# Moving a norm's gain and PSUM copy, two output products, and the order of a software pipeline in a hybrid decoder block

## The chip, the cores and the metric

The kernel runs on all 8 cores of one Trainium2 chip. Each core computes 2048 of the 16384 tokens (half a sequence of one of four batches), and no core talks to another. The metric is the device time of the slowest core, in microseconds. In the traces the engines are PE (TensorE: matmuls, and transposes as matmuls with an identity), PEld (its weight loads), DVE (VectorE), ACT (ScalarE), POOL (GpSimd) and SP (SyncE, which only issues DMAs here). Each engine executes its own instructions in order.

## The reference

```
h = rms_norm(x, norm_mix_g)
proj = h @ w_in                                  # 1024 -> 7*1024
gb, gc, xa, za, u, v, zb = split(proj)
a = gb * causal_dwconv3(gc * xa) * silu(za)
b = gelu(u) * (tril(W_s) @ LayerNorm(gelu(v)) + b_s) * silu(zb)
x = x + concat([a, b]) @ w_out                   # 2048 -> 1024
h = rms_norm(x, norm_x_g);  m = rms_norm(mem, norm_mem_g)
x = x + (softmax(h @ w_q @ k.T / 16) @ v) @ w_xo # 4 heads, 256 memory rows, k, v = m @ w_kv
out = rms_norm(x, norm_final_g)
```

rms_norm(x, g) is x * rsqrt(mean(x*x) + 1e-6) * g over 1024 channels.

## The kernel before

The program is written as a list of operations with keys that they read and write; each engine gets its own in the order in which they were written, and a wait is put where an operation needs what another engine's operation wrote or still reads. P.barrier makes the next operation of every engine but PE wait for the last one that every engine was given before.

**First part.** norm_T_tile takes 128 tokens: SP loads them, ACT squares and sums a row (L329), POOL makes the inverse root (L331, L334), DVE scales the row to bf16 (L336), PE transposes it in eight pieces into one PSUM bank (L340), and evac, which is written one tile later, multiplies by the gain while it copies the bank to hT (L346). After four such tiles (a group of 512 tokens) the first block column of w_in is multiplied for that group (main_mm, L381), and the next group follows. The remaining columns of w_in then run over all four groups: conv branch, z branch, and last the "v" and "u" columns of the spatial gating. A v step (v_step) is a generator of four pieces: product and Gelu; transposes (L406) and row statistics, which POOL turns into a scale; ACT's normalisation (L428); the spatial product (L434) and DVE's two instructions on it (L437, L442). At the end three v steps are still active and advance() finishes them.

**Second part.** Behind the barrier, POOL issues the two halves of w_xo (L661; both write the place of hT, so the second waits for the first), SP loads gfin and x. For each of 16 tiles of 128 tokens, tile_gen has seven steps:

- 1: product with w_out (32 matmuls, L688), residual add (DVE, L692), Square (ACT, L697), rstd (POOL, L666 and L669), scaled row (DVE, L700).
- 2: transposes of that row (L705), gain and copy (DVE, L708).
- 3: q (64 small matmuls, L715), two copies (ACT, L720).
- 4: scores (16 matmuls, L727), two exponentials (ACT, L731).
- 5: product with the values (L737) and row sums (L742), reciprocal and two multiplies (DVE, L745, L748).
- 6: transposes (L755), copy (ACT, L758).
- 7: product with w_xo (16 matmuls, L764), add (DVE, L768), Square (ACT, L773), rstd (POOL), final scale (DVE, L777), store (SP, L780).

Three tiles are in flight, each with two PSUM banks of its own. One turn of the loop over n writes the steps of three tiles in the order of a table, tile and step:

```
((n, 1), (n - 1, 3), (n - 2, 6), (n, 2), (n - 1, 4), (n - 2, 7), (n - 1, 5))
```

## Time and profile before

| | |
|---|---|
| median of the runs | 873.43 us (873.24 to 873.61) |
| the profiled execution | 871.1 us, span of its slowest core 869.6 us |
| spans of the 8 cores | 854.1 to 869.6 us |
| PE busy | 742.0 us, 85% of the span |
| DVE, ACT, POOL busy | 353.6, 255.6, 160.8 us |
| the chain that ended last | PE 74%, DVE 10%, issue 5%, DMA 4%, POOL 3%, ACT 2% |

The profile shows the slowest core, 5. The first part ends near 531 us and the second begins there. The chain that ended last is followed back from the last instruction, at each step to what released it; "issue" is time in which an engine waited for nothing that the profile shows. A line is named by its number in the kernel before; PEclk is the granted TensorE clock as a share of 2.4 GHz.

### The profile page before, as it was taken

The page shows a single profiled execution, that of the slowest core. Times are in us where ns is not written, and L with a number is a line of the kernel's source. Part 1 is how long each engine was busy: PE and PEld are TensorE (multiplying, and loading weights), DVE is VectorE, ACT ScalarE, POOL GpSimd, SP SyncE. Part 2 cuts the span into 40 slices and gives each one's busy share as a digit, 9 for nine tenths or more (in the row PEclk, how much of TensorE's full clock was granted, in tenths as well). Part 3 has the DMA queues.
Part 4 walks back from the last instruction along what each step waited for, and adds up shares of the span by engine and source line. Part 5 has one row for each costly group of instructions (what it writes and reads, how often), then busy time and mean ns, then how long its engine had stood idle before and what let it go on. Part 6 is the DMA issues. An engine that isn't in the chain of part 4 may idle for free.

```text
span 869.6 us, 14649 instructions; the slowest of 8 cores (854.1 to 869.6 us)
## 1 busy us (share of the span) xinstructions
PE 742.0 (85%) x5000; PEld 401.5 (46%) x5000; DVE 353.6 (41%) x759; ACT 255.6 (29%) x494; POOL 160.8 (18%) x307
## 2 busy tenths in 40 slices
PE   0666798999899999999999995699998889999983
PEld 0333345444444443444454542455566555555561
DVE  0566324254455344003666663223433433333332
ACT  2322111212111111335666662122223322222231
POOL 2431210001102111112555541101000000100000
PEclk9967798999999999999999997799999999999997
DMA  9996342223748532941422304301221111111201
GB/s 212 189 206 148 25 48 25 21 29 37 100 59 113 69 35 27 136 47 13 49 28 26 38 2 126 69 2 49 75 72 49 50 49 50 49 50 49 92 31 48
DMA packets 75624, 56.34 MB, mean 65 GB/s; under 512 B 60448, under 2 KB 64544, under 8 KB 75552
## 3 DMA queue, kind: packets, MB, share of 16 engines
q0 software_dynamic: 67056, 27.60, 27.1%
q1 hardware_dynamic: 8496, 27.82, 9.7%
q8 instruction: 41, 0.67, 0.3%
q14 instruction: 31, 0.25, 0.1%
HBM read 74.61 MB, written 8.39 MB: 95 GB/s over the span
## 4 chain that ended last, share of the span: by engine, by line
PE 74%; DVE 10%; issue 5%; DMA 4%; POOL 3%; ACT 2%; SPq 1%; DVEq 0%; POOLq 0%; ACTq 0%
PE ps L381 40%; PE ps L688 12%; PE ps L764 7%; PE ps L715 6%; DVE sb_regB L480 2%; PE ps L727 2%; DVE sb_regB L484 2%; DMA sb_regA<-w_xo 2%; PE ps L737 2%; DMA sb_mixT<-x 2%; DVE sb_regB L700 1%; PE ps L705 1%; POOL sb_regB L669 1%; PE ps L434 1%; PE ps L517 1%
## 5 line engine op out<-in xcount | busy, mean ns | idle before, releaser
L381 PE MATMUL ps<-sb_regA,sb_regB 128*128 128x512 bf16 x1792 | 406.7, 385 | 20.6 <-DVE sb_regB L484 10.4
L381 PEld LDWEIGHTS ps<-sb_regA,sb_regB 128*128 128x128 bf16 x1792 | 172.9, 98 | 231.7 <-issue 37.3
L688 PE MATMUL ps<-sb_wout,sb_mixT 128*128 128x512 bf16 x512 | 117.5, 389 | 0.0
L371 POOL DMA_DIRECT2D sb_regB<-w_in x56 | 51.4, 920 | 255.4 <-PE ps L381 247.5
L688 PEld LDWEIGHTS ps<-sb_wout,sb_mixT 128*128 128x128 bf16 x512 | 50.0, 100 | 60.1 <-issue 6.0
L450 ACT ACTIVATE sb_regB<-ps 128x512 bf16<-128x512 f32 x32 | 19.1, 597 | 167.3 <-PE ps L381 167.3
L458 DVE TENSOR_TENSOR sb_regB<-ps,sb_regB 128x512 bf16<-128x512 f32 x32 | 22.1, 690 | 105.6 <-PE ps L381 105.5
L764 PE MATMUL ps<-sb_regA,sb_regB 128*128 128x512 bf16 x256 | 62.7, 401 | 1.6 <-ACT sb_regB L758 1.6
L697 ACT ACTIVATE sb_regB<-sb_regB 128x1024 bf16<-128x1024 f32 x16 | 16.9, 1058 | 153.6 <-DVE sb_regB L692 153.6
L428 ACT ACTIVATE sb_regB<-psT,sb_regB 128x128 bf16<-128x128 bf16 x128 | 48.3, 459 | 44.4 <-POOL sb_regB L423 44.4
L715 PEld LDWEIGHTS ps<-sb_regB 128*128 128x128 bf16 x1024 | 58.4, 98 | 3.5
L715 PE MATMUL ps<-sb_regB 128*128 128x128 bf16 x1024 | 59.8, 219 | 0.0
L666 POOL TENSOR_SCALAR sb_regB<-sb_regB 128x1 f32<-128x1 f32 x32 | 6.1, 190 | 289.0 <-ACT sb_regB L697 146.2
L500 DVE TENSOR_TENSOR sb_mixT<-sb_mixT,sb_regB 128x512 bf16<-128x512 bf16 x32 | 13.6, 426 | 98.7 <-ACT sb_regB L498 98.7
L340 PE MATMUL psT<-sb_ident,sb_regB 128*128 128x128 bf16 x152 | 17.1, 282 | 41.2 <-DVE sb_regB L336 31.8
L480 DVE SCALAR_TENSOR_TENSOR sb_regB<-sb_regB,sb_convw 128x512 bf16<-128x512 bf16 x64 | 48.1, 752 | 6.7
L692 DVE TENSOR_TENSOR sb_regB<-ps,sb_regB 128x512 f32<-128x512 f32 x32 | 20.8, 687 | 64.0 <-DMA sb_regB<-x 51.7
L768 DVE TENSOR_TENSOR sb_regB<-ps,sb_regB 128x512 f32<-128x512 f32 x32 | 22.1, 692 | 50.5 <-PE ps L764 50.5
L705 PE MATMUL ps<-sb_ident,sb_regB 128*128 128x128 bf16 x128 | 10.5, 229 | 37.5 <-DVE sb_regB L700 37.4
L484 DVE TENSOR_TENSOR sb_regB<-ps,sb_regB 128x512 bf16<-128x512 f32 x32 | 22.1, 691 | 47.1 <-PE ps L381 44.9
L764 PEld LDWEIGHTS ps<-sb_regA,sb_regB 128*128 128x128 bf16 x256 | 25.7, 103 | 32.1 <-issue 8.4
L777 DVE SCALAR_TENSOR_TENSOR sb_regB<-sb_regB 128x1024 f32<-128x1024 f32 x16 | 20.6, 1285 | 38.3 <-POOL sb_regB L669 38.3
(79 smaller groups left out, 705.8 us busy)
## 6 DMA issues: line engine op xcount, KB each, us to landing
sb_regB<-w_in POOLq DMA_DIRECT2D x56, 256.0 KB, 5.4
sb_mixT<-x SPq DMA_DIRECT2D x16, 512.0 KB, 11.5
sb_regB<-x SPq DMA_DIRECT2D x16, 512.0 KB, 4.3
out<-sb_regB SPq DMA_DIRECT2D x16, 512.0 KB, 2.9
sb_wout<-w_kv POOLq DMA_DIRECT2D x4, 1024.0 KB, 35.0
sb_wout<-w_out POOLq DMA_DIRECT2D x4, 1024.0 KB, 10.5
sb_regB<-w_q POOLq DMA_DIRECT2D x2, 1024.0 KB, 10.0
sb_regA<-w_xo POOLq DMA_DIRECT2D x2, 1024.0 KB, 11.3
```

What stands on the lines that cost most here:

```text
L371: lambda e, slot=slot, col=col: e.dma_start(out=wblk[:, slot, :, :], in_=w_in_v[:, :, col:col + 128]),
L381: P.pe(lambda e, k=k, b=b: e.matmul(out=psf[b][:, :], lhsT=wblk[:, slot, k, :], rhs=hT[:, k, 2 + tg * 512:2 + (tg + 1) * 512], start=(k == ...
L428: P.act(lambda e, ck=ck: e.activation(out=Abf[:, par, ck, :], in_=psT[tb][:, ck * 128:(ck + 1) * 128], func=AF.Identity, scale=rs4[:, par, ...
L458: P.dve(lambda e: e.tensor_tensor(out=ybuf[:, jy, 2 + tg * 512:2 + (tg + 1) * 512], in0=psf[b2][:, :], in1=gcs[:, p2, :], op=ALU.mult), re ...
L480: P.dve(lambda e, kk=kk: e.scalar_tensor_tensor(out=ccv[:, p2, :], in0=ybuf[:, jy, tg * 512 + kk:tg * 512 + kk + 512], scalar=convw[:, j * ...
L484: P.dve(lambda e: e.tensor_tensor(out=gbc[:, p2, :], in0=psf[b][:, :], in1=ccv[:, p2, :], op=ALU.mult), reads=[("ps", b), ("ccv", p2)], wr ...
L688: P.pe(lambda e, cg=cg, jc=jc: e.matmul(out=psf[B[cg]][:, :], lhsT=mixT[:, jc, r0:r0 + 128], rhs=wout[:, jc, cg * 512:(cg + 1) * 512], sta ...
L692: P.dve(lambda e, cg=cg: e.tensor_tensor(out=x1[:, xl, cg * 512:(cg + 1) * 512], in0=psf[B[cg]][:, :], in1=x1[:, xl, cg * 512:(cg + 1) * 5 ...
L715: P.pe(lambda e, c=c, k=k, bq=bq: e.matmul(out=psf[bq][:, (c % 4) * 128:(c % 4 + 1) * 128], lhsT=wq[:, k, c * 128:(c + 1) * 128], rhs=Tb[: ...
L764: P.pe(lambda e, cg=cg, k=k: e.matmul(out=psf[B[cg]][:, :], lhsT=Tb[:, sl, k, :], rhs=wxo[:, k, cg * 512:(cg + 1) * 512], start=(k == 0), ...
L768: P.dve(lambda e, cg=cg: e.tensor_tensor(out=x1[:, xl, cg * 512:(cg + 1) * 512], in0=psf[B[cg]][:, :], in1=x1[:, xl, cg * 512:(cg + 1) * 5 ...
L777: P.dve(lambda e: e.scalar_tensor_tensor(out=x1[:, xl, :], in0=x1[:, xl, :], scalar=rsb[:, sl:sl + 1], in1=gfin, op0=ALU.mult, op1=ALU.mul ...
```

## The change

Three things are changed.

**The norm of x.** The gain of norm_mix is now a full row in SBUF (gmixb, 128x1024 f32, loaded by SP as its first DMA in place of the 4 KB gmix). DVE's scale of the row becomes a scalar_tensor_tensor that multiplies by the inverse root and by gmixb, and evac becomes a plain copy on ACT. The two tiles of mem keep the old path.

**Two products ahead of the barrier.** The 32 matmuls of step 1 are a function of their own, s1_pe. For tiles 0 and 1 it is called while the last three v steps are still being finished, before the barrier; step 1 of these two tiles then only does the rest.

**The table of the turn.** Step 2 of a tile moves to the turn after its step 1, step 4 and 5 to the turn after that, and steps 4 to 7 of a tile stand in one turn.

```diff
@@ norm_T_tile
-            P.dve(lambda e: e.tensor_scalar(out=hn[:, h3, :], in0=xs, scalar1=rs[:, s:s + 1], scalar2=None,
-                                            op0=ALU.mult),
-                  reads=xst_keys(s) + [("rs", s)], writes=[("hn", h3)])
+            if gfull is None:
+                P.dve(lambda e: e.tensor_scalar(out=hn[:, h3, :], in0=xs, scalar1=rs[:, s:s + 1], scalar2=None,
+                                                op0=ALU.mult),
+                      reads=xst_keys(s) + [("rs", s)], writes=[("hn", h3)])
+            else:
+                P.dve(lambda e: e.scalar_tensor_tensor(out=hn[:, h3, :], in0=xs, scalar=rs[:, s:s + 1], in1=gfull,
+                                                       op0=ALU.mult, op1=ALU.mult),
+                      reads=xst_keys(s) + [("rs", s), gkey], writes=[("hn", h3)])
...
             def evac():
-                P.dve(lambda e: e.tensor_tensor(out=dstT[:, :, dst_lo:dst_lo + n], in0=pv[:, :, src_lo:src_lo + n],
-                                                in1=gvec[:, :].unsqueeze(2).broadcast_to([128, 8, n]), op=ALU.mult),
-                      reads=[("ps", tb), gkey], writes=dst_keys)
+                if gfull is None:
...
+                else:
+                    P.act(lambda e: e.activation(out=dstT[:, :, dst_lo:dst_lo + n], in_=pv[:, :, src_lo:src_lo + n],
+                                                 func=AF.Copy),
+                          reads=[("ps", tb)], writes=dst_keys)
...
-                pend.append(norm_T_tile(x_d[tt * 128:(tt + 1) * 128, :], gmix, "gmix", hT, 2 + tt * 128, 0, 128,
-                                        [("hT", tg)]))
+                pend.append(norm_T_tile(x_d[tt * 128:(tt + 1) * 128, :], None, "gmixb", hT, 2 + tt * 128, 0, 128,
+                                        [("hT", tg)], gfull=gmixb))
...
+        def s1_pe(tt):
+            B = BIG[tt % NS2]
+            r0 = tt * 128
+            for cg in range(2):
+                for jc in range(16):
+                    P.pe(lambda e, cg=cg, jc=jc: e.matmul(out=psf[B[cg]][:, :], lhsT=mixT[:, jc, r0:r0 + 128],
+                                                          rhs=wout[:, jc, cg * 512:(cg + 1) * 512],
+                                                          start=(jc == 0), stop=(jc == 15)),
+                         reads=[("mix", jc, tt // 4), ("wout", jc // 4)], writes=[("ps", B[cg])])
+
+        EARLY_S1 = 2
+        for t_ in range(EARLY_S1):
+            s1_pe(t_)
+            advance()
         while active:
             advance()
 
         P.barrier(exempt=("pe",))
...
-        def tile_gen(tt):
+        def tile_gen(tt, skip_pe=False):
...
+            if not skip_pe:
+                s1_pe(tt)
...
-            for (t, k) in ((n, 1), (n - 1, 3), (n - 2, 6), (n, 2), (n - 1, 4), (n - 2, 7), (n - 1, 5)):
+            for (t, k) in ((n - 2, 4), (n - 1, 2), (n - 2, 5), (n, 1), (n - 2, 6), (n - 1, 3), (n - 2, 7)):
                 if 0 <= t < NT:
                     if k == 1:
-                        gens[t] = tile_gen(t)
+                        gens[t] = tile_gen(t, skip_pe=(t < EARLY_S1))
```

ACT's order in one group of 512 tokens of the first part, before (four Squares, then the first columns' copy and Silu, and the next group's Squares):

```order
L468 ACTIVATE sb_mixT<-ps 128x512
L329 ACTIVATE sb_regB<-sb_mixT 128x1024 x4
L450 ACTIVATE sb_regB<-ps 128x512
L468 ACTIVATE sb_mixT<-ps 128x512
L329 ACTIVATE sb_regB<-sb_mixT 128x1024 x4
```

And after, where L329 is the Square, L356 the copy of evac, and L460 and L478 are the first columns' copy and Silu:

```order
L478 ACTIVATE sb_mixT<-ps 128x512
L329 ACTIVATE sb_regB<-sb_mixT 128x1024 x2
L356 ACTIVATE sb_regA<-psT 128x8x128
L329 ACTIVATE sb_regB<-sb_mixT 128x1024
L356 ACTIVATE sb_regA<-psT 128x8x128
L329 ACTIVATE sb_regB<-sb_mixT 128x1024
L356 ACTIVATE sb_regA<-psT 128x8x128 x2
L460 ACTIVATE sb_regB<-ps 128x512
```

The third Square now stands behind the first tile's copy, and the fourth behind the second's.

PE's order between the two parts, before (L381 the last product of w_in, L434 and L406 spatial products and transposes of the v steps, L688 step 1 and L705 step 2):

```order
L381 MATMUL ps<-sb_regA,sb_regB 128x512 x16
L434 MATMUL ps<-sb_regB 128x128 x4
L406 MATMUL psT<-sb_ident,sb_regB 128x128 x4
L434 MATMUL ps<-sb_regB 128x128 x4
L406 MATMUL psT<-sb_ident,sb_regB 128x128 x4
L434 MATMUL ps<-sb_regB 128x128 x8
L688 MATMUL ps<-sb_wout,sb_mixT 128x512 x32
L705 MATMUL ps<-sb_ident,sb_regB 128x128 x8
L688 MATMUL ps<-sb_wout,sb_mixT 128x512 x32
L715 MATMUL ps<-sb_regB 128x128 x64
```

And after (L391, L444, L416, L655 and L726 are the same five):

```order
L391 MATMUL ps<-sb_regA,sb_regB 128x512 x16
L444 MATMUL ps<-sb_regB 128x128 x4
L416 MATMUL psT<-sb_ident,sb_regB 128x128 x4
L655 MATMUL ps<-sb_wout,sb_mixT 128x512 x32
L444 MATMUL ps<-sb_regB 128x128 x4
L416 MATMUL psT<-sb_ident,sb_regB 128x128 x4
L655 MATMUL ps<-sb_wout,sb_mixT 128x512 x32
L444 MATMUL ps<-sb_regB 128x128 x8
L726 MATMUL ps<-sb_ident,sb_regB 128x128 x8
L736 MATMUL ps<-sb_regB 128x128 x64
```

The two products stand among the v steps' last pieces, and step 2 of tile 0 is followed at once by its step 3.

PE's order in one turn of the second part, before (steps 1, 3, 6, 2, 4, 7, 5; of step 5 the first of four heads):

```order
L688 MATMUL ps<-sb_wout,sb_mixT 128x512 x32
L715 MATMUL ps<-sb_regB 128x128 x64
L755 MATMUL ps<-sb_ident,sb_regB 128x128 x8
L705 MATMUL ps<-sb_ident,sb_regB 128x128 x8
L727 MATMUL ps<-sb_regB,sb_kT 128x128 x16
L764 MATMUL ps<-sb_regA,sb_regB 128x512 x16
L737 MATMUL ps<-sb_Vt,sb_regB 128x256 x2
L742 MATMUL psT<-sb_onesb,sb_regB 128x1 x2
```

And after (L655 step 1, L776 step 6, L736 step 3, L785 step 7, L748 step 4, L726 step 2, L758 and L763 step 5):

```order
L655 MATMUL ps<-sb_wout,sb_mixT 128x512 x32
L776 MATMUL ps<-sb_ident,sb_regB 128x128 x8
L736 MATMUL ps<-sb_regB 128x128 x64
L785 MATMUL ps<-sb_regA,sb_regB 128x512 x16
L748 MATMUL ps<-sb_regB,sb_kT 128x128 x16
L726 MATMUL ps<-sb_ident,sb_regB 128x128 x8
L758 MATMUL ps<-sb_Vt,sb_regB 128x256 x2
L763 MATMUL psT<-sb_onesb,sb_regB 128x1 x2
```

Step 7, which stood between step 4 and step 5, now stands ahead of both, and 8 transposes stand between them.

ACT's order in such a turn, before (Square of step 7, Square of step 1, copies of step 3 and step 6, exponentials of step 4):

```order
L773 ACTIVATE sb_regB<-sb_regB 128x1024
L697 ACTIVATE sb_regB<-sb_regB 128x1024
L720 ACTIVATE sb_regB<-ps 128x512 x2
L758 ACTIVATE sb_regB<-ps 128x1024
L731 ACTIVATE sb_regB<-ps 128x512 x2
```

And after (L718 Square of step 1, L779 copy of step 6, L741 copies of step 3, L794 Square of step 7, L752 exponentials):

```order
L718 ACTIVATE sb_regB<-sb_regB 128x1024
L779 ACTIVATE sb_regB<-ps 128x1024
L741 ACTIVATE sb_regB<-ps 128x512 x2
L794 ACTIVATE sb_regB<-sb_regB 128x1024
L752 ACTIVATE sb_regB<-ps 128x512 x2
```

The exponentials stand directly behind the Square of step 7 of the tile before, and step 6's copy behind the Square of step 1.

## Rows read from the trace of the kernel before

**Rows 1.** windows, core 5: PE, PEld, DVE, ACT, POOL busy (instructions), PEclk, DMA, GB/s

```profile
0.00:20.00 20.00, 1.01 (x8) 0.77 (x8) 0.75 (x1) 4.11 (x6) 4.28 (x13) 1.00 0.93 209
...
587.00:819.00 232.00, 208.16 (x1920) 135.57 (x1919) 87.77 (x120) 63.37 (x109) 17.72 (x48) 0.98 0.17 56
```

**Rows 2.** timeline at the start: start us, us, engine, line, operation [idle before <-releaser]

```profile
17.91 1.06 ACT L329 ACTIVATE sb_regB<-sb_mixT 128x1024 bf16<-128x1024 f32 x1 [9.30 <-DMA sb_mixT<-x]
```

**Rows 3.** timeline of the norm of tokens 1024 to 1535

```profile
58.56 1.05 ACT L329 ACTIVATE sb_regB<-sb_mixT 128x1024 bf16<-128x1024 f32 x1
...
61.01 0.75 DVE L336 TENSOR_SCALAR sb_regB<-sb_mixT,sb_regB 128x1024 bf16<-128x1024 f32 x1
...
67.94 1.23 DVE L346 TENSOR_TENSOR sb_regA<-psT,sb_gmix 128x1024 bf16<-128x1024 bf16 x1 [0.20 <-PE psT L340]
...
69.31 1.01 PE L381 MATMUL ps<-sb_regA,sb_regB 128*128 128x512 bf16 x2 [1.55 <-DVE sb_regA L346]
```

**Rows 4.** groups of instructions: busy us, mean ns | idle before, releaser

```profile
L437 DVE SCALAR_TENSOR_TENSOR sb_regB<-ps,sb_lng,sb_regB 128x512 bf16<-128x512 f32 x32 | 23.8, 745 | 3.8 <-PE ps L434 3.8
...
L777 DVE SCALAR_TENSOR_TENSOR sb_regB<-sb_regB 128x1024 f32<-128x1024 f32 x16 | 20.6, 1285 | 38.3 <-POOL sb_regB L669 38.3
...
L758 ACT ACTIVATE sb_regB<-ps 128x1024 bf16<-128x1024 bf16 x16 | 16.4, 1026 | 6.0 <-PE ps L755 6.0
```

**Rows 5.** timeline between the two parts

```profile
519.25 0.39 PE L406 MATMUL psT<-sb_ident,sb_regB 128*128 128x128 bf16 x4
...
523.09 0.59 PE L406 MATMUL psT<-sb_ident,sb_regB 128*128 128x128 bf16 x4
...
530.94 0.42 DVE L442 TENSOR_TENSOR sb_mixT<-sb_mixT,sb_regB 128x512 bf16<-128x512 bf16 x1
...
547.00 0.74 POOL L661 DMA_DIRECT2D sb_regA<-w_xo  x1 [14.23 <-DMA sb_regA<-w_xo]
...
549.73 1.01 PE L705 MATMUL ps<-sb_ident,sb_regB 128*128 128x128 bf16 x8 [11.14 <-DVE sb_regB L700]
```

**Rows 6.** chain of waits, second part: start us, us, what

```profile
550.74 8.47 PE ps L688 x32
...
586.72 6.93 PE ps L688 x32
...
619.12 0.89 PE ps L727 x16
620.01 3.45 PE ps L764 x16
...
624.52 6.93 PE ps L688 x32
...
643.52 6.93 PE ps L688 x32
...
818.97 6.93 PE ps L688 x32
```

**Rows 7.** timeline of one turn of the second part

```profile
624.36 1.06 ACT L773 ACTIVATE sb_regB<-sb_regB 128x1024 bf16<-128x1024 f32 x1 [3.61 <-DVE sb_regB L768]
...
626.66 1.28 DVE L777 SCALAR_TENSOR_TENSOR sb_regB<-sb_regB 128x1024 f32<-128x1024 f32 x1 [2.39 <-POOL sb_regB L669]
...
632.93 1.29 DVE L692 TENSOR_TENSOR sb_regB<-ps,sb_regB 128x512 f32<-128x512 f32 x2 [3.50 <-DMA sb_regB<-x]
...
637.52 0.61 PE L705 MATMUL ps<-sb_ident,sb_regB 128*128 128x128 bf16 x8 [2.05 <-DVE sb_regB L700]
```

**Rows 8.** timeline, first exponentials and what waits for them

```profile
565.73 1.09 ACT L731 ACTIVATE sb_regB<-ps 128x512 bf16<-128x512 f32 x2
...
566.47 0.27 PE L737 MATMUL ps<-sb_Vt,sb_regB 128*128 128x256 bf16 x1 [1.67 <-ACT sb_regB L731]
...
566.96 0.27 PE L737 MATMUL ps<-sb_Vt,sb_regB 128*128 128x256 bf16 x1 [0.22 <-ACT sb_regB L731]
```

**Rows 9.** timeline of the end

```profile
856.08 6.00 PE L764 MATMUL ps<-sb_regA,sb_regB 128*128 128x512 bf16 x16 [1.27 <-ACT sb_regB L758]
```

More of the change, by code:

```diff
@@ L209, in build_program @@
     gfin_d = din("gfin", [128, D])
+    gmixb_d = din("gmixb", [128, D])
     convw_d = din("convw", [128, 24])
@@ L296, in build_program @@
         trilb = ar.alloc([128], BF16)
+        gmixb = ar.alloc([1024], F32)
         p1_end = ar.off
@@ L305, in build_program @@
         cdma("pool", ident[:], ident_d, "ident")
-        cdma("sp", gmix[:], gmix_d, "gmix")
+        cdma("sp", gmixb, gmixb_d, "gmixb")
         P.pool(lambda e: e.memset(mhalf[:], -0.5), writes=["mhalf"])
@@ L575, in flush @@
                 pend.pop(0)()
-        pend.append(norm_T_tile(xh_d, gmix, "gmix", hT, 0, 126, 2, [("hT", "h")]))
+        pend.append(norm_T_tile(xh_d, None, "gmixb", hT, 0, 126, 2, [("hT", "h")], gfull=gmixb))
         late_consts()
@@ L641, in build_program @@
         ar.off = WQ_EL
-        NS2 = 3
         gfin = ar.alloc([1024], F32)
@@ L686, in tile_gen @@
             for cg in range(2):
-                for jc in range(16):
-                    P.pe(lambda e, cg=cg, jc=jc: e.matmul(out=psf[B[cg]][:, :], lhsT=mixT[:, jc, r0:r0 + 128],
-                                                          rhs=wout[:, jc, cg * 512:(cg + 1) * 512],
-                                                          start=(jc == 0), stop=(jc == 15)),
-                         reads=[("mix", jc, tt // 4), ("wout", jc // 4)], writes=[("ps", B[cg])])
                 P.dve(lambda e, cg=cg: e.tensor_tensor(out=x1[:, xl, cg * 512:(cg + 1) * 512], in0=psf[B[cg]][:, :],
@@ L814, in _prep_inputs @@
         "gfin": f(np.broadcast_to(np.asarray(inp["norm_final_g"], dtype=np.float32)[None, :], (128, D))),
+        "gmixb": f(np.broadcast_to(np.asarray(inp["norm_mix_g"][0], dtype=np.float32)[None, :], (128, D))),
         "convw": f(np.asarray(inp["conv_w"][0], dtype=np.float32).reshape(3, 8, 128).transpose(2, 1, 0).reshape(128, 24)),
```

11 lines of the change are left out of this document (6 added, 5 removed).

## Prediction

> **What bounds the kernel now.** I read the chain of waits first, then the windows, then the timeline at the three places that the diff touches. The second part is bound by TensorE, with one hole in every turn: the chain passes from the w_out product of one turn to the next in 19.00 us (624.52 to 643.52, [rows 6]), and 2.05 us of that TensorE waits for the scaled row of the tile whose w_out product it has just finished [rows 7]. So 16.95 us of a turn is work. The twelve turns between 586.72 and 818.97 [rows 6] take 19.35 us on average, 4.2 us more in all than twelve turns of 19.00; the granted clock of that stretch is 0.98 [rows 1], so part of it ran at the lower of its two levels (1.2 instead of 2.4 GHz). The start is bound by another thing: in each of the four groups of 512 tokens TensorE waits while four tiles are squared, scaled, transposed and copied. The third group goes from its first Square at 58.56 to its first product at 69.31, 10.75 us [rows 3], and the last wait there is for VectorE's copy out of PSUM. The first 20 us are bound by DMA: its share is 0.93 at 209 GB/s [rows 1], and the first Square of a token tile starts at 17.91, released by its load [rows 2].
>
> **Part 1, the norm.** Per tile VectorE loses the copy (1.23 us) and its scale grows from 0.75 us [rows 3] to, I take, 1.28, the row of the one scalar_tensor_tensor of this width [rows 4]; the bounds are 0.75 and 1.28. ScalarE gains a copy; the row of its copy of 128x1024 from PSUM has 1.03 us [rows 4]. What decides is ScalarE's order: before, four Squares stood together; now the copy of the first tile stands ahead of the third Square, and that of the second ahead of the fourth. From the first Square of a group, 0: the first scale starts at 2.45 as before [rows 3] and ends at 3.7; transposes, 0.6 to 1.0 us (0.61 in [rows 7], 1.01 in [rows 5]), end at 4.9; ScalarE copies from 5.0 to 6.0; the third Square runs from 6.0 to 7.05, where it was the third in a row before. The copy of the second tile runs to 8.1 and the fourth Square to 9.15. From a Square's start to what its rstd releases it is 2.30 us (624.36 to 626.66, [rows 7]), so the fourth scale runs from 10.4 to 11.7, its transposes to 12.8, its copy from 12.9 to 13.95, and the first product starts at 14.1, against 10.75. With the shorter transposes it is 13.3. That is 2.5 to 3.3 us more, I take 3, for three groups 9. The first group also gets gmixb ahead of everything on SP's queue: 0.52 MB at 209 GB/s is 2.5 us for every load behind it. On POOL the three w_in issues between the second and third rstd now fall into ScalarE's longer wait, which gives about as much back as the order costs; I take 3, with 0.5 (the load hidden) and 5.5 (both in full) as bounds. The halo copy is 16 columns and nothing. Everything behind waits for TensorE in order, so nothing returns it: **+12, between +8 and +15.5**.
>
> By the Trainium skill, "Perfetto Trace Analysis", Optimizing Scalar/DVE Operations, work may be offloaded to ScalarE if VectorE is saturated; there the copies would leave the chain, and the sum would be by what VectorE saves (the first rival). The trace speaks against it here: VectorE is the last wait of the group, but ScalarE is not free, since its own Squares feed the same chain.
>
> **Part 2, two w_out products ahead of the barrier.** Before, TensorE finished the transposes at 519.25 (0.39 us, [rows 5]) and then worked through the last three v steps with holes, up to VectorE's last multiply, 530.94 to 531.36; that one releases the barrier, and behind it POOL issues the first w_xo load, waits 14.23 us for it, issues the second at 547.00, and only then gets to the rstd of tile 0, whose transposes start at 549.73 [rows 5]. After, tile 0's product fills 519.64 to 526.6 at the 6.93 us of [rows 6]. But the transposes of the last v step, at 523.09 before, now stand behind it and start at about 526.9, and the last two spatial products stand behind tile 1's product, which ends at 534.2. VectorE has two pairs of instructions after that, 0.75 [rows 4] and 0.42 us [rows 5] with some 0.1 between, so it ends near 537.1 and not 531.4: the barrier, both w_xo loads, the first x1 loads and tile 0's transposes come **5.7 us later**. What leaves the path behind them is tile 1's product, 8.47 us [rows 6]. It also was the cover for VectorE's 1.2 us multiply after tile 0's transposes (+1.5 with its handovers), and it had raised the clock: the 64 small q products then cost up to 2 us more. Last, the first full turn (tile 3's) has more ahead of its w_out product than before, +1.5. Sum: 5.7 − 8.5 + 1.5 + 2 + 1.5 = **+2, between −2 and +4**.
>
> **Part 3, the order of the turn.** Transposes of a tile now come a turn after its w_out product, so the 2.05 us wait goes. The x1 load goes with it: it lands late before (VectorE idle 3.50 us for it, [rows 7]), while now its consumer stands behind 2.5 us more of TensorE work and its result is wanted a turn later. What is late next is the softmax. Step 4 (scores) is followed by 0.6 us of transposes and then at once by step 5, which needs the exponentials; before, the 3.45 us of step 7 stood between. Also on ScalarE the two exponentials stand behind the Square that closes step 7 of the tile before. Let 0 be the end of step 7 (620.01 + 3.45 = 623.46, [rows 6]). Its Square starts at 0.90 (624.36) and takes 1.06 [rows 7]. So the exponentials start at 1.96. The first product that reads one begins 0.74 after their start and waits 0.22 more for the second (565.73, 566.47, 566.96, [rows 8]); step 5 takes 1.05 from its start (623.46 to 624.52, [rows 6]). So the next w_out product starts at 1.96 + 0.74 + 0.22 + 1.05 = 3.97 to 4.2 instead of 0.89 + 0.60 + 1.05 = 2.54: a new wait of about 1.6. The turn is 16.95 + 1.6 = 18.6 us. Step 6's copy on ScalarE now stands behind the Square of the turn's w_out product; it ends about 3 us after that product and is wanted 4 us after it, behind step 6 and step 3, so it stays hidden with 1 us to spare. Twelve turns: 12 × (18.6 − 19.35) = **−9**. If the stretches at the lower clock come back as before, −5; if the wait is 2.0, 0; if all goes well, −10.
>
> **The end.** Before it takes 50.6 us from the last w_out product (818.97, [rows 6]) to the end of the span, 869.6; in it the last step 7 ran in 6.00 instead of 3.45 us [rows 9]. After, the last tile has steps 4 to 7 alone, but the rest of the turn stands ahead of it as before: 14.4 us from that product to the end of step 7 of tile 13 (16.95 less steps 2, 4 and 5), 15 for tile 14's last four steps with tile 15's q between them, 11 for tile 15's last four, and 7.5 from there to the end as before (862.1 to 869.6), 47.9 at the full clock and 50.5 with the last step as slow as before: **−1, between −2.5 and +2**.
>
> **The sum**: +12 + 2 − 9 − 1 = +4. The profiled execution took 871.1 us (span 869.6), the median is 873.4; the sum on the median gives **877 us**. No part is large, and two of them have opposite signs.
>
> **Rivals.** (1) The copies cost ScalarE nothing that anyone waits for, and each group is bound by VectorE at 1.28 instead of 1.98 us per tile: 2.8 us less per group, 11 in all. Then −11 + 2 − 9 − 1 gives 854. For it: the copy on VectorE is the last wait of a group [rows 3]. Against it: the third and fourth Squares stand behind copies. This is the rule named above. (2) The exponentials are ready in time and a turn is 16.95 us: 12 × (19.35 − 16.95) = 29 less, so +12 + 2 − 29 − 1 gives 857. It would need them to pass the Square on ScalarE. (3) Slower: the holes of each turn, now ahead of and within step 5, let the granted clock fall in the w_out product behind them. It took 8.47 us where it started after a hole [rows 6], 1.54 more than 6.93; in all 14 turns that is 21.6 us and gives 899, and from ten turns on the kernel is slower by over 2%. For it: 6.00 us in the last step after a hole of 1.27 [rows 9]. Against it: before, a hole of 2.05 in every turn left the clock at 0.98 [rows 1].
>
> **How the numbers follow.** 2% of the median is 17.5 us, about what a measurement of this kernel can tell from no change: faster is under 856, slower over 891. The forecast has 0.79, and its bounds, not all at one end, give 866 to 890. Rival 1 has 0.07, rival 2 has 0.07, and rival 3 has 0.07. For 8 in 10 the range reaches to rival 2 below: 857 to 890. Faster by over 2%: rival 1 and half of the second's spread, with a little for the forecast's own, 0.12; slower: rival 3 where it passes ten turns and the forecast's upper edge, 0.09; the same, 0.79.
>
> **What would show it.** Part 1: a group's stretch from first Square to first product near 13.5 to 14 us, with ScalarE idle between its second Square and its first copy. Part 2: the second w_xo issue near 553 plus what part 1 added. Part 3: turns of 18.6, TensorE waiting for ScalarE's exponentials and no longer for VectorE's scale. I am wrong if a group takes under 11 us, if turns are near 17 or over 20, or if the second part's clock leaves 0.98.

## The result, and the profile after

The changed kernel takes 879.32 us (median of 11 runs, 877.6 and up) against 871.52 us for the kernel before (10 runs, among them the two behind the 873.43 us of the table above) on the same chip: a ratio of **1.0108, 95% interval 1.0083 to 1.0133**. Medians are of all runs, but every ratio is of the fast runs alone (of the ten runs before, two took 955 us and the other eight have a median of 869.7). In a second comparison (below) the ratio was 1.0047 (1.0029 to 1.0065), with the kernel before at 875.4. By the ratios the change costs 4 to 9 us, and neither comparison is over 2%. The profiled execution took 879.45 us, with a span of 877.6 on its slowest core, against 871.1 and 869.6.

First the chain of waits in the page of the changed kernel, as shares of the span by engine.

```profile
PE 73%; DVE 9%; issue 6%; ACT 5%; DMA 4%; POOL 1%; SPq 0%; DVEq 0%; ACTq 0%; POOLq 0%
```

ScalarE now holds 5% of the chain, some 44 us. Most of it is in two places, the norm groups and the turn. The first is seen in the timeline of the third group, the stretch of [rows 3].

```profile
63.83 1.05 ACT L329 ACTIVATE sb_regB<-sb_mixT 128x1024 bf16<-128x1024 f32 x1
...
66.28 1.28 DVE L341 SCALAR_TENSOR_TENSOR sb_regB<-sb_mixT,sb_regB 128x1024 bf16<-128x1024 f32 x1
66.56 1.41 POOL L334 TENSOR_TENSOR sb_regB<-sb_regB,sb_mhalf 128x1 f32<-128x1 f32 x1
...
68.08 1.28 DVE L341 SCALAR_TENSOR_TENSOR sb_regB<-sb_mixT,sb_regB 128x1024 bf16<-128x1024 f32 x1 [0.51 <-POOL sb_regB L334]
68.41 1.03 ACT L356 ACTIVATE sb_regA<-psT 128x1024 bf16<-128x1024 bf16 x1 [2.41 <-PE psT L345]
69.33 1.05 ACT L329 ACTIVATE sb_regB<-sb_mixT 128x1024 bf16<-128x1024 f32 x1
...
71.44 1.05 ACT L329 ACTIVATE sb_regB<-sb_mixT 128x1024 bf16<-128x1024 f32 x1
...
73.76 1.28 DVE L341 SCALAR_TENSOR_TENSOR sb_regB<-sb_mixT,sb_regB 128x1024 bf16<-128x1024 f32 x1 [0.85 <-POOL sb_regB L334]
...
76.35 1.02 ACT L356 ACTIVATE sb_regA<-psT 128x1024 bf16<-128x1024 bf16 x1 [1.11 <-PE psT L345]
...
77.49 0.14 PEld L391 LDWEIGHTS ps<-sb_regA,sb_regB 128*128 128x128 bf16 x2 [1.56 <-issue]
```

The copy at 68.41 stands between the second and the third Square, the third Square starts 5.50 us after the first, and the last scale begins at 73.76. The record of the first matmul is missing in this trace; its weights load at 77.49, 13.7 us after the first Square, against 10.75 before. The other two groups go from 42.30 to 56.38 and from 86.32 to 100.38, 14.1 us each. The first product of all starts at 33.2 instead of 31.15. No run separates how much of these 2.1 us is the longer load of the gain and how much the order.

Next the place between the two parts, which answers to [rows 5], in the timelines of POOL and of TensorE.

```profile
551.61 0.85 POOL L687 DMA_DIRECT2D sb_regA<-w_xo  x1 [5.36 <-DVE sb_mixT L452]
565.99 0.74 POOL L687 DMA_DIRECT2D sb_regA<-w_xo  x1 [13.53 <-DMA sb_regA<-w_xo]
...
568.72 1.01 PE L726 MATMUL ps<-sb_ident,sb_regB 128*128 128x128 bf16 x8 [20.02 <-DVE sb_regB L721]
571.21 5.46 PE L736 MATMUL ps<-sb_regB 128*128 128x128 bf16 x64 [1.48 <-DVE sb_regB L729]
```

Tile 0's transposes come 19.0 us later than before. Of this 14.4 are there already at the last w_in matmul, which starts at 533.2 instead of 518.8 on the slowest core of each trace (on the mean of the eight cores 13.1 later). The other 4.6 are the barrier, 5.3 later behind that matmul, less 0.7, since POOL's wait for the first w_xo load is 13.53 us and not 14.23 [rows 5]. Behind it tile 1's product is gone, and the q products take 5.46 us instead of 3.74, at a granted clock of 0.67 from 571.0 to 576.8. Then the chain of waits at four w_out products, and one turn on ScalarE and TensorE in the timeline; they answer to [rows 6 to 8].

```profile
600.34 6.85 PE ps L655 x31
...
619.00 6.85 PE ps L655 x31
...
656.60 8.54 PE ps L655 x31
...
676.95 6.85 PE ps L655 x31
```

```profile
633.16 1.06 PE L748 MATMUL ps<-sb_regB,sb_kT 128*128 128x128 bf16 x16
...
634.22 1.06 ACT L794 ACTIVATE sb_regB<-sb_regB 128x1024 bf16<-128x1024 f32 x1 [3.65 <-DVE sb_regB L789]
...
635.27 1.06 ACT L752 ACTIVATE sb_regB<-ps 128x512 bf16<-128x512 f32 x2
...
636.00 0.27 PE L758 MATMUL ps<-sb_Vt,sb_regB 128*128 128x256 bf16 x1 [1.33 <-ACT sb_regB L752]
636.48 0.27 PE L758 MATMUL ps<-sb_Vt,sb_regB 128*128 128x256 bf16 x1 [0.22 <-ACT sb_regB L752]
```

A turn is 18.66 us; two are longer, 18.94 us up to 656.60 and 20.35 us from there to 676.95. The scores end at 634.2, but ScalarE takes the Square that closes step 7 first and the exponentials at 635.27; TensorE waits 1.33 and 0.22 us for them. The table of TensorE's waits sums this up.

```profile
PE ps L758 <- ACT sb_regB L752: 25.4, 32, 1.8
PE ps L726 <- DVE sb_regB L721: 20.0, 1, 20.0
```

The wait of 2.05 us for the scaled row is left only once, at tile 0; the wait for exponentials is there in all 16 turns. Last the windows of the second part's turns and the last step 7.

```profile
582.00:827.00 245.00, 222.93 (x2058) 144.13 (x2082) 94.49 (x129) 68.41 (x117) 19.21 (x52) 0.99 0.15 53
```

```profile
865.16 5.02 PE L785 MATMUL ps<-sb_regA,sb_regB 128*128 128x512 bf16 x15 [1.64 <-ACT sb_regB L779]
```

Over the whole stretch the granted clock is 0.99. Only the w_out product at 656.60 ran clearly lower: 8.54 us instead of 6.85, at a granted clock of 0.80 from 656.6 to 665.2. The w_out product of tile 15 starts at 826.2, so twelve turns took 225.9 us instead of 232.25, and the end took 51.4 us instead of 50.6. From the slowest core of one trace to that of the other: +14.4 to the last w_in matmul, −0.8 from there to the product of tile 3, −6.4 in the turns, +0.7 at the end: +7.9, and the spans differ by 8.0.

### The profile page after: what moved, and what is told of

It reads as the page before. It is cut to its first block, busy times and chain, and to the rows that moved or that the text cites. A ratio compares the mean times of both kernels' runs of the same rounds, so it can differ in the third digit from the quotient of the medians.

```text
span 877.6 us, 14560 instructions; the slowest of 8 cores (867.9 to 877.6 us)
## 1 busy us (share of the span) xinstructions
PE 731.9 (83%) x4923; PEld 400.7 (46%) x5000; DVE 343.9 (39%) x742; ACT 270.8 (31%) x511; POOL 160.7 (18%) x307
## 4 chain that ended last, share of the span: by engine, by line
PE 73%; DVE 9%; issue 6%; ACT 5%; DMA 4%; POOL 1%; SPq 0%; DVEq 0%; ACTq 0%; POOLq 0%
PE ps L391 40%; PE ps L655 12%; PE ps L736 7%; PE ps L785 6%; DVE sb_regB L490 2%; PE ps L758 2%; ACT sb_regB L752 2%; DVE sb_regB L494 2%; DMA sb_regA<-w_xo 2%; ACT sb_regB L329 2%; DMA sb_mixT<-x 2%; DVE sb_regB L789 1%; DVE sb_regB L341 1%; PE ps L527 1%; PE ps L776 1%
## 5 line engine op out<-in xcount | busy, mean ns | idle before, releaser
L391 PE MATMUL ps<-sb_regA,sb_regB 128*128 128x512 bf16 x1748 | 402.9, 385 | 24.9 <-DVE sb_regB L494 11.6
L391 PEld LDWEIGHTS ps<-sb_regA,sb_regB 128*128 128x128 bf16 x1792 | 172.9, 98 | 232.4 <-issue 38.0
L655 PE MATMUL ps<-sb_wout,sb_mixT 128*128 128x512 bf16 x496 | 111.6, 383 | 1.2
L381 POOL DMA_DIRECT2D sb_regB<-w_in x56 | 50.9, 912 | 258.0 <-PE ps L391 250.7
L655 PEld LDWEIGHTS ps<-sb_wout,sb_mixT 128*128 128x128 bf16 x512 | 49.3, 98 | 57.9 <-issue 2.2
L736 PE MATMUL ps<-sb_regB 128*128 128x128 bf16 x1024 | 63.1, 225 | 1.5 <-DVE sb_regB L729 1.5
L718 ACT ACTIVATE sb_regB<-sb_regB 128x1024 bf16<-128x1024 f32 x16 | 16.9, 1057 | 152.4 <-DVE sb_regB L713 152.4
L460 ACT ACTIVATE sb_regB<-ps 128x512 bf16<-128x512 f32 x32 | 19.1, 597 | 141.6 <-PE ps L391 141.6
L736 PEld LDWEIGHTS ps<-sb_regB 128*128 128x128 bf16 x1024 | 61.2, 101 | 1.7 <-issue 1.7
L785 PE MATMUL ps<-sb_regA,sb_regB 128*128 128x512 bf16 x240 | 56.0, 387 | 2.4 <-ACT sb_regB L779 1.6
L510 DVE TENSOR_TENSOR sb_mixT<-sb_mixT,sb_regB 128x512 bf16<-128x512 bf16 x32 | 13.6, 425 | 98.7 <-ACT sb_regB L508 98.7
L713 DVE TENSOR_TENSOR sb_regB<-ps,sb_regB 128x512 f32<-128x512 f32 x32 | 21.9, 690 | 58.8 <-DMA sb_regB<-x 35.9
L758 PE MATMUL ps<-sb_Vt,sb_regB 128*128 128x256 bf16 x128 | 21.5, 269 | 25.4 <-ACT sb_regB L752 25.4
L345 PEld LDWEIGHTS psT<-sb_ident,sb_regB 128*128 128x128 bf16 x152 | 13.6, 130 | 57.6 <-issue 57.6
L785 PEld LDWEIGHTS ps<-sb_regA,sb_regB 128*128 128x128 bf16 x256 | 24.8, 100 | 29.3 <-issue 3.9
```

Of the source, the lines that this page charges most:

```text
L345: P.pe(lambda e, kc=kc: e.transpose(out=psT[tb][:, kc * 128:(kc + 1) * 128], in_=hn[:, h3, kc * 128:(kc + 1) * 128], identity=ident[:]), r ...
L381: lambda e, slot=slot, col=col: e.dma_start(out=wblk[:, slot, :, :], in_=w_in_v[:, :, col:col + 128]),
L391: P.pe(lambda e, k=k, b=b: e.matmul(out=psf[b][:, :], lhsT=wblk[:, slot, k, :], rhs=hT[:, k, 2 + tg * 512:2 + (tg + 1) * 512], start=(k == ...
L655: P.pe(lambda e, cg=cg, jc=jc: e.matmul(out=psf[B[cg]][:, :], lhsT=mixT[:, jc, r0:r0 + 128], rhs=wout[:, jc, cg * 512:(cg + 1) * 512], sta ...
L736: P.pe(lambda e, c=c, k=k, bq=bq: e.matmul(out=psf[bq][:, (c % 4) * 128:(c % 4 + 1) * 128], lhsT=wq[:, k, c * 128:(c + 1) * 128], rhs=Tb[: ...
L758: P.pe(lambda e, h=h, mt=mt: e.matmul(out=psf[B[h // 2]][:, (h % 2) * 256:(h % 2 + 1) * 256], lhsT=Eb[:, sl, mt, h, :], rhs=Vt[:, mt, h * ...
```

## Experiments

**The parts alone.** Theory: copies ahead of Squares on ScalarE cost the start, and the Square ahead of the exponentials costs the turn what the new order had gained. Rivals for each part stand in the expectations. The kernel before took 874.64 us beside these four.

Part 1 alone:

```diff
-        EARLY_S1 = 2
+        EARLY_S1 = 0
...
-            for (t, k) in ((n - 2, 4), (n - 1, 2), (n - 2, 5), (n, 1), (n - 2, 6), (n - 1, 3), (n - 2, 7)):
+            for (t, k) in ((n, 1), (n - 1, 3), (n - 2, 6), (n, 2), (n - 1, 4), (n - 2, 7), (n - 1, 5)):
```

> Part 1 alone: the gain multiplied in with the scale on VectorE and the copies out of PSUM on ScalarE; the second part is as in the kernel before. Theory A (the copies of tiles 1 and 2 stand ahead of the Squares of tiles 3 and 4 on ScalarE, and TensorE gets nothing back): a group takes 14 to 14.5 us from its first Square to its first product instead of 10.75, the first group 2 us more, and the kernel 11 to 14 us longer than before, 882 to 886. Rival B (ScalarE has room, VectorE's 1.98 us per tile bound the group): groups under 10 us, and the time 5 to 11 us under the kernel before. Rival C (the change costs nothing by itself, and the 14 us by which the changed kernel's last w_in product came later belong to other things): within 3 us of the kernel before.

Measured: 883.68 us, ratio 1.0109 (1.009 to 1.0127), +9.0 by the medians and +9.5 by the ratio. In its timeline the third group starts and ends so:

```profile
63.22 1.05 ACT L329 ACTIVATE sb_regB<-sb_mixT 128x1024 bf16<-128x1024 f32 x1
...
77.31 8.75 PE L391 MATMUL ps<-sb_regA,sb_regB 128*128 128x512 bf16 x32 [1.32 <-ACT sb_regA L356]
```

That is 14.1 us; the others are 13.8 and 13.7. The last w_in matmul starts at 530.5 us on the slowest core, against 518.8 before, and it is 11.7 us later on the mean of the eight cores as well. Theory A by the groups and by the time itself (882 to 886); the difference to the kernel before is some 2 us under its range, so not all of the 11.7 us is in the time. Where the rest went no run shows.

Part 2 alone (the norm and the table of the turn as before):

```diff
-                pend.append(norm_T_tile(x_d[tt * 128:(tt + 1) * 128, :], None, "gmixb", hT, 2 + tt * 128, 0, 128,
-                                        [("hT", tg)], gfull=gmixb))
+                pend.append(norm_T_tile(x_d[tt * 128:(tt + 1) * 128, :], gmix, "gmix", hT, 2 + tt * 128, 0, 128,
+                                        [("hT", tg)]))
...
-            for (t, k) in ((n - 2, 4), (n - 1, 2), (n - 2, 5), (n, 1), (n - 2, 6), (n - 1, 3), (n - 2, 7)):
+            for (t, k) in ((n, 1), (n - 1, 3), (n - 2, 6), (n, 2), (n - 1, 4), (n - 2, 7), (n - 1, 5)):
```

> Part 2 alone: the w_out products of tiles 0 and 1 ahead of the barrier; norm and order of the turn as before. Theory A (the barrier comes 5 to 6 us later, tile 1's product leaves the path behind it, and what was covered by it takes most of that back): between 2 us less and 3 us more than before. Rival B (a full product of 7 to 8.5 us leaves the path): 5 to 8 us less. Rival C (nothing leaves the path, the barrier is only later): 5 us more.

Measured: 872.65 us, ratio 0.999 (0.9963 to 1.0017), so −0.9 us, between −3.2 and +1.5. Theory A. In its timeline the second w_xo issue still stands ahead of tile 0's rstd, and TensorE waits for that:

```profile
555.57 0.74 POOL L687 DMA_DIRECT2D sb_regA<-w_xo  x1 [16.20 <-DMA sb_regA<-w_xo]
...
558.30 1.01 PE L726 MATMUL ps<-sb_ident,sb_regB 128*128 128x128 bf16 x8 [22.70 <-DVE sb_regB L721]
```

Part 3 alone (the norm as before, EARLY_S1 = 0, the new table):

```diff
-                pend.append(norm_T_tile(x_d[tt * 128:(tt + 1) * 128, :], None, "gmixb", hT, 2 + tt * 128, 0, 128,
-                                        [("hT", tg)], gfull=gmixb))
+                pend.append(norm_T_tile(x_d[tt * 128:(tt + 1) * 128, :], gmix, "gmix", hT, 2 + tt * 128, 0, 128,
+                                        [("hT", tg)]))
...
-        EARLY_S1 = 2
+        EARLY_S1 = 0
```

> Part 3 alone: the new order of the steps in a turn, with the w_out products of tiles 0 and 1 in the loop, behind the barrier; norm as before. Theory A (the wait for the scaled row goes, but the exponentials of a tile stand on ScalarE behind the Square that closes step 7 of another, which makes a new wait of 1.3 + 0.2 us a turn): turns of 18.6 to 18.8 us, and the kernel 4 to 9 us under the one before, 863 to 868. Rival B (the wait goes and none comes): turns of 17, 25 to 29 us less. Rival C (the new order gives nothing by itself, the shorter turn of the changed kernel comes with the early products): turns of 19.2 or more, within 3 us of before.

Measured: 866.72 us, ratio 0.991 (0.989 to 0.993), −7.9. All turns from tile 3 on are 18.66 us, and its waits have

```profile
PE ps L758 <- ACT sb_regB L752: 25.1, 32, 1.8
```

Theory A: the new wait comes with the table alone.

Parts 2 and 3 (the norm as before, the rest as in the changed kernel):

```diff
-                pend.append(norm_T_tile(x_d[tt * 128:(tt + 1) * 128, :], None, "gmixb", hT, 2 + tt * 128, 0, 128,
-                                        [("hT", tg)], gfull=gmixb))
+                pend.append(norm_T_tile(x_d[tt * 128:(tt + 1) * 128, :], gmix, "gmix", hT, 2 + tt * 128, 0, 128,
+                                        [("hT", tg)]))
```

> Parts 2 and 3 together, with the norm as before: the changed kernel less its part 1. Theory A (the parts add up): the changed kernel's time less the 11 to 14 us of part 1, so 866 to 869, and the sum of what the two parts alone gave to within 3 us. Rival B (the parts depend on one another, the later start of part 1 covers loads that the second part then waits for): over 3 us off that sum.

Measured: 865.91 us, ratio 0.990 (0.9883 to 0.9917), −8.7, and the parts alone give −0.9 and −7.9. They add. But part 1's +1.09% and this −1.0% make 1.001, not the 1.0108 of the result, so the changed kernel was timed again.

> The changed kernel itself once more, on one chip with the next three. Part 1 alone gave +1.09% and parts 2 and 3 together -1.0%, so if they add, the changed kernel stands at a ratio of 0.998 to 1.004. In its own comparison it stood at 1.0108, as if parts 2 and 3 were worth nothing behind part 1. Theory A (they add, and the two comparisons differ by the chip or by the time of the kernel before in them, which went from 866 to 875): 0.998 to 1.006. Rival B (part 1 takes the gain of the others away): 1.008 to 1.013 again.

Measured: 878.49 us, ratio 1.0047 (1.0029 to 1.0065), with the kernel before at 875.38. Inside theory A: the changed kernel has nearly the same time in both comparisons (879.3 and 878.5), and it is the kernel before that differs between them (871.5 and 875.4). The spans of the traces add to within 1 us (+12.1 for part 1 and −5.0 for parts 2 and 3, against +8.0). But 1.0047 is still 0.4%, some 3 us, over the 1.001 of the sum; the parts were timed on another chip than this run, so whether they cost that much by standing together is open.

**What makes a group 14 us.** The Squares of a group ahead of its scales and copies (norm_T_tile is a generator that stops behind its rstd):

```diff
                    reads=[("tms", s), "mhalf"], writes=[("rs", s)])
+            yield
...
-            return evac
+            pend.append(evac)
...
+            fronts = []
             for tt in range(4 * tg, 4 * tg + 4):
-                pend.append(norm_T_tile(x_d[tt * 128:(tt + 1) * 128, :], None, "gmixb", hT, 2 + tt * 128, 0, 128,
-                                        [("hT", tg)], gfull=gmixb))
-                flush(1)
+                fronts.append(norm_T_tile(x_d[tt * 128:(tt + 1) * 128, :], None, "gmixb", hT, 2 + tt * 128, 0, 128,
+                                          [("hT", tg)], gfull=gmixb))
+                next(fronts[-1])
...
+            for front in fronts:
+                for _ in front:
+                    pass
+                flush(1)
```

> The changed kernel with one thing moved in part 1: the four Squares of a group and their rstd are written ahead of its scales, transposes and copies, so that no copy stands ahead of a Square on ScalarE. Theory A (the order on ScalarE is what made a group 14.3 us): 9 to 10.5 us from first Square to first product, 11 to 17 us less than the changed kernel. Rival B (the copy on ScalarE is itself the cost, by its 1.03 us and the 0.5 us between its end and the product): a group stays at 12.5 us or more, 0 to 6 us less. Rival C (the groups wait for loads): as rival B, with the first Squares released late by DMA.

Measured: 871.15 us, ratio 0.9958 (0.9936 to 0.9979), 7.3 us less than the changed kernel beside it. No theory fits whole: the groups are 12.1, 11.7 and 11.7 us, between A and B. C falls: no load is waited for there. Its timeline shows what else is in it (the fourth Square, a scale and the rstd beside it, the next scale, and the weights of the first product):

```profile
65.12 1.04 ACT L329 ACTIVATE sb_regB<-sb_mixT 128x1024 bf16<-128x1024 f32 x1
...
66.24 1.28 DVE L342 SCALAR_TENSOR_TENSOR sb_regB<-sb_mixT,sb_regB 128x1024 bf16<-128x1024 f32 x1 [0.51 <-POOL sb_regB L334]
66.56 1.37 POOL L334 TENSOR_TENSOR sb_regB<-sb_regB,sb_mhalf 128x1 f32<-128x1 f32 x1
...
68.03 1.28 DVE L342 SCALAR_TENSOR_TENSOR sb_regB<-sb_mixT,sb_regB 128x1024 bf16<-128x1024 f32 x1 [0.51 <-POOL sb_regB L334]
...
73.70 0.14 PEld L392 LDWEIGHTS ps<-sb_regA,sb_regB 128*128 128x128 bf16 x2 [1.56 <-issue]
```

The four Squares stand together, the last one from 65.12, but the scales come every 1.79 us: each waits for its rstd, and POOL's pow, 0.56 us when VectorE is idle, ends 0.41 us after the scale beside it. So the wide scale paces the group, with the rstd between two scales. The next kernel takes the wide scale away by leaving the gain of the first norm out, and keeps the Squares first:

```diff
-                P.dve(lambda e: e.scalar_tensor_tensor(out=hn[:, h3, :], in0=xs, scalar=rs[:, s:s + 1], in1=gfull,
-                                                       op0=ALU.mult, op1=ALU.mult),
+                P.dve(lambda e: e.tensor_scalar(out=hn[:, h3, :], in0=xs, scalar1=rs[:, s:s + 1], scalar2=None,
+                                                op0=ALU.mult),
```

> The run with the Squares first, with the scale of the tiles back to one factor (the gain of the first norm is left out of the computation), so 0.75 instead of 1.28 us on VectorE; the copies stay on ScalarE. Theory A (with the Squares first, a group is paced by the scale and the rstd, since POOL's second rstd step lasts as long as the scale beside it, 1.37 to 1.40 us instead of 0.56, and the next scale waits for it): first Square to first product 9 to 10 us instead of 11.7 to 12.1, and 6 to 11 us less than with the wide scale. Rival B (the group is paced by the copies and their handovers): groups stay over 11.2 us, under 4 us less.

Measured: 863.8 us, ratio 0.9887 (0.9857 to 0.9918), with groups of 10.0, 9.6 and 9.6 us. The kernel with the wide scale was timed on another chip, at a ratio of 0.9958: by the two ratios the narrow scale gives 6.2 us. Theory A, at its edge for the time. In its timeline two scales, the pow between them and the first product of the group whose first Square starts at 58.49:

```profile
62.20 0.75 DVE L342 TENSOR_SCALAR sb_regB<-sb_mixT,sb_regB 128x1024 bf16<-128x1024 f32 x1 [0.51 <-POOL sb_regB L334]
62.52 0.84 POOL L334 TENSOR_TENSOR sb_regB<-sb_regB,sb_mhalf 128x1 f32<-128x1 f32 x1
...
63.47 0.75 DVE L342 TENSOR_SCALAR sb_regB<-sb_mixT,sb_regB 128x1024 bf16<-128x1024 f32 x1 [0.51 <-POOL sb_regB L334]
...
68.10 6.13 PE L392 MATMUL ps<-sb_regA,sb_regB 128*128 128x512 bf16 x20 [1.32 <-ACT sb_regA L357]
```

The scales come every 1.27 us, and again the pow ends 0.41 us after the scale. On average of the three groups that is 13.9 us in the changed kernel, 11.8 with the Squares first, 9.7 with the narrow scale as well, and 10.75 before. So, mended in this sequence, the 3.2 us that a group grew are 2.1 for the order on ScalarE and 2.1 for the wide scale, and the copies themselves, once no Square stands behind them, give 1.0 back.

**What makes a turn 18.66 us.** Step 7 is cut in two; its Square and what follows become a step 8 behind the next tile's scores:

```diff
+            yield
             q2b = sqc["n"] % 2
...
-        for n in range(NT + 2):
-            for (t, k) in ((n - 2, 4), (n - 1, 2), (n - 2, 5), (n, 1), (n - 2, 6), (n - 1, 3), (n - 2, 7)):
+        for n in range(NT + 3):
+            for (t, k) in ((n - 2, 4), (n - 3, 8), (n - 1, 2), (n - 2, 5), (n, 1), (n - 2, 6), (n - 1, 3), (n - 2, 7)):
```

> The changed kernel with one thing moved in part 3: what follows a tile's last product (the Square, its rstd, the final scale and the store) is written behind the scores and exponentials of the next tile, so that the Square stands behind the exponentials on ScalarE. Theory A (the exponentials come late because that Square stands ahead of them): TensorE's wait for the exponentials goes from 25.4 us to under 6, turns of 16.9 to 17.4 us instead of 18.7, and 16 to 24 us less than the changed kernel. Rival B (the exponentials are late by their own length behind the scores): the wait stays over 15 us, under 8 us less. Rival C (the wait goes and another takes its place, for the copy of step 6 or the x1 load): turns of 18 or more all the same.

Measured: 861.87 us, ratio 0.9851 (0.9827 to 0.9875), 16.6 us less than the changed kernel beside it; turns of 17.28 us, but for two (17.39 and 17.53). Theory A. In its table of TensorE's waits, and in its timeline, the exponentials stand ahead of the Square, and step 5 starts where the transposes end:

```profile
PE ps L758 <- ACT sb_regB L752: 5.1, 18, 1.2
```

```profile
650.66 1.09 ACT L752 ACTIVATE sb_regB<-ps 128x512 bf16<-128x512 f32 x2 [3.33 <-PE ps L748]
...
651.41 0.27 PE L758 MATMUL ps<-sb_Vt,sb_regB 128*128 128x256 bf16 x1
651.64 1.06 ACT L795 ACTIVATE sb_regB<-sb_regB 128x1024 bf16<-128x1024 f32 x1
```

**What had made the hole before.** In the timeline of the kernel before, SP issues a store and then the load that [rows 7] wait for:

```profile
628.02 0.34 SPq L780 DMA_DIRECT2D out<-sb_regB  x1
628.45 0.38 SPq L685 DMA_DIRECT2D sb_regB<-x  x1
```

The store waits for the final scale of another tile, which ends at 627.94 [rows 7], and the load of this tile stands behind it on SP's queue; it is there at 632.93. The kernel before, with that load a turn earlier (load_x1 is the line taken out, as a function):

```diff
-            P.dma("sp", "x1s%d" % xl, lambda e: e.dma_start(out=x1[:, xl, :], in_=x_d[r0:r0 + 128, :]), writes=X1K)
...
+        load_x1(0)
         for n in range(NT + 2):
+            if n + 1 < NT:
+                load_x1(n + 1)
```

> The kernel before with one thing changed: the x1 load of a tile is issued a turn earlier. Its turn of 19.00 us has a hole of 2.05 us, in which TensorE waits for the scaled row of the tile whose w_out product it has just finished. Theory A (the hole is the late load: VectorE waits 3.50 us for it in the turn): with the load early the hole is under 0.5 us, and the twelve turns and the two around them take 16 to 24 us less than before, with nothing of parts 1 to 3. Rival B (the hole is the chain from the add over Square, rstd and scale, some 4 us, that has to fit behind the w_out product whatever the load does): hole over 1.3 us and under 8 us less.

Measured: 845.06 us, ratio 0.9664 (0.9637 to 0.9691): some 30 us less, without any of the three parts. Theory A, and more than its range, since the range counted 2.05 us a turn and the twelve turns of 19.35 us on average became 17.03, all of them. Its timeline of SP, its waits and its chain:

```profile
631.84 0.33 SPq L783 DMA_DIRECT2D sb_regB<-x  x1
646.16 0.34 SPq L779 DMA_DIRECT2D out<-sb_regB  x1
```

```profile
PE ps L704 <- DVE sb_regB L699: 12.3, 2, 11.8
```

```profile
625.63 6.93 PE ps L687 x32
...
642.66 6.93 PE ps L687 x32
```

TensorE's wait for the scaled row (37.4 us in 15 before) is left at the first two tiles only. The same two edits in the changed kernel:

```diff
-            P.dma("sp", "x1s%d" % xl, lambda e: e.dma_start(out=x1[:, xl, :], in_=x_d[r0:r0 + 128, :]), writes=X1K)
...
+        load_x1(0)
         for n in range(NT + 2):
+            if n + 1 < NT:
+                load_x1(n + 1)
```

> The changed kernel with the same early x1 load. VectorE waits 35.9 us in all for these loads there. Theory A (in the new order nothing on the path waits for the load: turns are 18.66 us to a hundredth, whatever the load does, set by the Square ahead of the exponentials): within 2 us of the changed kernel, turns 18.6 to 18.7. Rival B (the load reaches the Squares and exponentials through VectorE): turns under 18.0, and over 8 us less.

Measured: 879.52 us, ratio 1.0068 (1.0044 to 1.0093), turns of 18.66 to 18.67 us but for one (18.94). VectorE's wait for these loads fell from 35.9 us to 6.8, once, and TensorE's for the exponentials stayed at

```profile
PE ps L757 <- ACT sb_regB L751: 25.4, 32, 1.8
```

Theory A: in the new order the load is not on the path that sets the turn.

**Better versions.** The kernel before with the early load, the two early products of part 2, and a second w_xo load that doesn't count as a write of the space that the first has taken:

```diff
-                  writes=HT_KEYS + [("wxo", g)])
+                  writes=(HT_KEYS if g == 0 else []) + [("wxo", g)])
```

> The kernel before with its norm and its order of the turn, the x1 load a turn earlier as in the run with the early load (845 us), the two early w_out products of part 2, and the second w_xo load no longer waiting for the first. Theory A (the early load holds the turn at 17.03 us; early products save 1 us, as they did alone; the second load lands earlier and tile 0's rstd, queued behind its issue, with it): 836 to 843 us. Rival B (early products and the w_xo load are worth nothing, TensorE then waits for the loads themselves): 844 to 847.

Measured: **837.57 us, ratio 0.9582 (0.9554 to 0.961)**, the fastest kernel of the study, by theory A. In its timeline both w_xo issues stand together, the rstd of tile 0 waits for its Square alone, and TensorE's idle time there is 13.67 us (22.70 with the early products alone):

```profile
537.78 1.60 POOL L687 DMA_DIRECT2D sb_regA<-w_xo  x2 [5.71 <-DVE sb_mixT L452]
...
546.58 0.18 POOL L692 TENSOR_SCALAR sb_regB<-sb_regB 128x1 f32<-128x1 f32 x1 [7.19 <-ACT sb_regB L717]
...
548.54 1.01 PE L725 MATMUL ps<-sb_ident,sb_regB 128*128 128x128 bf16 x8 [13.67 <-DVE sb_regB L720]
```

And the changed kernel with all its mends: the Squares first and the cut step 7 by the diffs above, and the x1 load of the next tile issued behind step 8:

```diff
+                if k == 8 and n + 1 < NT:
+                    load_x1(n + 1)
```

> The changed kernel with all three parts and its two orders mended: the Squares of a group first, the Square behind step 7 and what follows it behind the next exponentials, and the x1 load issued ahead of the tile's w_out product by a turn. Theory A (the mends add: 7 us for the first, 17 for the second, and 0.25 us a turn for the load): 848 to 855 us, turns near 17.0, still no better than the kernel before with the early load alone (845), because part 1 keeps a cost. Rival B (they don't add, the Square behind the exponentials holds up the next step on ScalarE): over 858. Rival C (part 1 costs nothing once the Squares stand first): under 845.

Measured: 858.7 us, ratio 0.9819 (0.9789 to 0.9848). Without its two longest runs (874.74 and 906.3), which the ratio leaves out, the median is 857.0: 2 us over A's range and 1 us under B's. B's mechanism isn't there: the turns are 17.28 us, as with the cut alone, and the wait for exponentials is 5.1 us again. The load gives nothing here either, so the 0.25 us a turn that A took for it (3 us) were wrong. On its slowest core POOL's wait for the first w_xo load is 16.24 us (13.53 in the changed kernel), 2.7 more. The two mends' own ratios would make 0.976; whether the rest is that load or the spread of the cores is open. By the ratios (0.9819 and 0.9664) it is 13.6 us slower than the early load alone.

## Why the prediction was right, step by step

The forecast was +4 us with a range of 857 to 890 on a median of 873. The measured +4 to +9 lies there, by the mechanisms that it named; of the four terms, part 2 and the end came out with the other sign, both within their bounds. That 877 came within 2.3 us of 879.32 is in part luck: from trace to trace the four terms missed by +2.4, −2.8, +2.6 and +1.7, +4 in all, and the 873.4 that the sum was added to is the median of two runs, where all ten have 871.5.

- **Part 1, +12.** Right: groups of 13.7 to 14.1 us against 14.1 (13.3 with the shorter transposes) by the working, the first group 2.1 us later against 3, +11.7 us at the last w_in matmul for part 1 alone and +13.1 in the changed kernel (means of the eight cores), +9.5 in the time of part 1 alone. One sentence in it was too narrow: "What decides is ScalarE's order". With the order mended a group still takes 11.8 us: the wide scale, with the rstd that it holds up, costs as much as the order. The working had the scale's own length in it, and in the changed kernel only one pow of a group (1.41 us) runs beside a scale, so the size came out right all the same.
- **Rival 1, free copies.** It falls for this kernel, but not for good: with the Squares first and a narrow scale, which leaves the gain out, groups are 9.6 to 10.0 us, 1.0 less than before on average, where the rival said 2.8. What is left is the chain of scale and rstd: the pow ends 0.41 us after the scale beside it, whether that takes 0.75 or 1.28 us. By the Trainium skill, "SBUF — State Buffer", section "SBUF: two separate sides", VectorE and GpSimd share a port pair, and whichever starts first holds it for its whole instruction, if VectorE's is in a two-port mode or has two inputs in SBUF (the latter against a GpSimd instruction that reads SBUF). The trace agrees for the wide scale, which has two such inputs: the pow beside it takes 1.41 us instead of 0.56. In which mode the narrow scale ran no run shows.
- **Part 2, +2.** Sign wrong, inside its bounds: −0.8 in the trace, −0.9 alone (interval from −3.2 to +1.5). The barrier came 5.3 us later behind the last w_in matmul (5.7 foreseen), the wait for the first w_xo load was 0.7 shorter, and the q products cost 1.7 more (2). The term that failed most is "the first full turn (tile 3's) has more ahead of its w_out product than before, +1.5": from tile 2's product to tile 3's it is 18.66 us instead of 18.24, only +0.4, since tile 2's product takes 6.85 us (31 of its 32 matmuls are recorded) instead of 8.13, which the sum had left out.
- **Part 3, −9.** Right: turns of 18.66 us against 18.6, and a wait of 1.33 + 0.22 us against 1.6, twelve turns −8.3 where the table was changed alone; −6.4 in the changed kernel's trace, since two of its turns were longer (18.94 and 20.35). That the Square is the cause is shown: with it, and what follows it, behind the exponentials the turn is 17.28 and the kernel 16.6 us faster.
- **Rival 2, exponentials in time.** Not here, but this is what the cut step 7 makes of the kernel: 861.9, where the rival said 857 from 873.
- **Rival 3, the clock.** It came once in twelve turns, not in all: the one w_out product of 8.54 us, behind a wait of 1.61 us for the exponentials instead of 1.33, costs 1.7 us, about what the rival had for each turn. The other eleven products stood behind such holes too and took 6.85 us, and the granted clock is 0.99 from 582 to 827.
- **The x1 load**, which "goes with it": shown by the early load in both kernels, worth 30 us in the old order and nothing in the new. The prediction read the row [3.50 <-DMA] as one more wait on the way to the scaled row and priced it inside the 2.05 us. In the old order it was the cause of the whole hole, and of what the turns were longer than 19.00.
- **The end, −1.** +0.7; its last step 7 took 5.02 us, where the same product takes 3.42 in the turns.
